# Index scores from split operands one unit earlier, and packed halo heads, in a two-layer streaming encoder on 8 cores

## The chip, the cores and the metric

The kernel runs on one Trainium2 chip, as one program on each of 8 cores. The cores don't exchange data while they run. The metric is the device time of one launch, in microseconds (us), as the slowest of the 8 cores has it.

## What is computed

One inference step of an encoder with two layers, for a prompt of 1024 frames and for 64 sample frames that have 512 frames of cached keys and values behind them. The width is 1024, a head has 64 numbers, and everything is fp32. Cut to what matters here:

```python
def even_project(xn, pos, w_in, ...):        # layer 0
    aq, ak, av, iq, ik, iw, bq, bk, bv = split_cols(xn @ w_in, EVEN_SIZES)
    ...  # rotary and norms; iq: 8 heads of index queries, ik: one index key of 64

def dsa_attention(q, iq, iw, k, v, ik, q_pos, k_pos, topk):              # heads A
    rel = relu(einsum('btnd,bsd->btns', iq, ik))
    score = einsum('btns,btn->bts', rel, iw)
    score = where(admissible, score, -inf)
    sel_score, sel = lax.top_k(score, topk)       # 256 keys (sample: 144)
    ...  # softmax attention of 8 heads over the chosen keys

def band_attention(q, k, v, q_pos, k_pos, n_left, rel_bias, sinks):      # heads B and C
    ...
    p = e / (sum(e) + exp(s - m))                 # C alone has sinks

# layer 0: x += concat(A, B) @ w_out;   layer 1: x += C(16 heads, window 128) @ w_out
# each layer: x += swiglu(rmsnorm(x) @ w_ffn_in) @ w_ffn_out
```

All sub-layers begin with an RMS norm. Beside the hidden states the step returns the new keys and values.

## The kernel before

**Tiles.** Keys lie in 8 slots of 128 frames. A core's own 128 prompt rows are slot 7 (OWN, tile t = 0), its halo is slot 6 (HALO, tile t = 1): on the first core the 64 sample rows, on the others the rows ahead of its own tile, of which layer 1's window needs the last 64. The attention of layer 0 runs for both tiles, that of layer 1 for 128 own rows and 64 halo rows.

**Split products.** Every weight product of fp32 is three products of fp32r operands: w_hi by act_hi, w_hi by act_lo, w_lo by act_hi (L683 to L685). A weight chunk is loaded by SyncE into a ring of four buffers, ScalarE copies it to w_hi (`split_hi`, L405), and GpSimd and VectorE each subtract a share of it for w_lo (L410, VectorE's by `split_lo_rest`). A chunk's buffers come free when the unit that uses it is through.

**Units of layer 0's projection.** TensorE computes 26 units of 8 contraction steps k, three products each: 0 to 7 are index and A keys and A values (ikv) of the eight slots, 8 and 9 the index queries iq (own, halo), 10 to 15 the B keys bk, 16 to 21 the B values bv, 22 and 23 bq, 24 and 25 aq. A unit's squares are ScalarE's (L973), its sums VectorE's (`sums`, L1441), then GpSimd makes the norm factors (L1241 on), and VectorE's `finish` scales and rotates (L1484 to L1511). At the end of unit u TensorE transposes unit u - 2 (`turn`, L649 and L652), and the turned columns are copied: by ScalarE (`turned_out`), or by VectorE for the slots with cached keys (`blend`, L1513), which adds them to what the cache put there. `tr_out` counts these copies.

**Index scores.** 32 pieces (tile, head, group of 512 keys) are made between the projection's products, a pair after each k of units 12 and 13 (`pieces_in`, `FIRST_PIECE_UNIT`). A piece is one fp32 product (`piece`, L655 to L662) of a head's 64 rows; the two of a pair take array rows 0 to 63 and 64 to 127. ScalarE applies relu (L1046), VectorE adds the weighted result to `score` (`weigh`). The first piece waits for `tr_out` up to the halo's queries.

**Search.** The 256th score is found by bisection on 16-bit halves. VectorE's list of items `SEARCH` (`topk_item`, counts at L1404) is dealt out after units (`ITEMS_AFTER`) and in attention steps (`ITEMS_AT_STEP`). For the own tile ScalarE counts (`own_items`, L1002, `OWN_AFTER`) down to bit `OWN_LATE`, and VectorE does the bits below that in the attention.

**Attention.** `PLANS` lists the steps: layer 0 has 16 of two heads (B own 0 to 3, B halo 4 to 7, A halo 8 to 11, A own 12 to 15), layer 1 has 8 of four heads (C own 0 to 3, C halo 4 to 7). A step is logits on TensorE (L760), row maxima on VectorE (L1675), exponentials on ScalarE (L1081), transposes (L788), their copy to PT on ScalarE (L1107) and products with values (L805) one to three steps later. Groups of 8 heads are scaled on VectorE (L1649), split by ScalarE and GpSimd (`out_hi` L1115, `out_lo` L1306), and put into the output projection's operand (in layer 1 by `take_heads`, L1557 to L1567). The output projection (`out_project`, L847) starts on one half of the heads and then waits for all groups. In layer 1 the halo's queries are taken in two halves by `take_queries` (L1535 to L1542).

**Order.** Each engine runs one fixed list. VectorE's for a projection unit is, in the lines that matter here:

```python
if early:                      # opens a pair of ikv units, last unit, or a unit with pieces
    finish(layer, u - 1)
...
sums(layer, u)
if u and not early:
    finish(layer, u - 1)
...
split_lo_rest(dve, ...)        # layer 0: u == 6, then u 7 to 10
blend(layer, u - 2)
topk_items(ITEMS_AFTER.get(u, 0))
```

Of the kernel before, what the change touches and what calls it, by code (L numbers as in the profile page):

```python
# [81 lines left out]
PACKED += [("sinks", 16), ("rank", 2), ("computed", 1)]  # L82
# [20 lines left out]
FIRST_PIECE_UNIT = 12  # L103
# [13 lines left out]
OWN_LATE = 8  # L117
# [16 lines left out]
ITEMS_AFTER = {12: 4, 13: 4, 14: 6, 15: 3, **{u: 10 for u in range(16, 22)}, 22: 3, 23: 3, 24: 3}  # L134
ITEMS_AT_STEP = [1, 5, 6, 6, 5, 5, 5, 5] + [6] * 4
# [3 lines left out]
OWN_AFTER = {13: 1, 14: 1, 15: 1, **{u: 2 for u in range(16, 22)}, 18: 3, 20: 3, 22: 1, 23: 2}  # L139
# [51 lines left out]
def build(nc, a):  # L191
    ctx = ExitStack()
    with ctx:
# [62 lines left out]
        kT_b, iqT, ikT = z("kT_b", [P, 4, B_SLOTS, P], 64), z("iqT", [P, 2, 4, P], 76), z("ikT", [P, SLOTS * P], 80)  # L256
# [372 lines left out]
        def _(pe):  # L629
# [35 lines left out]
            def project(layer):  # L665
                for u, (g, s) in enumerate(UNITS[layer]):
# [1316 lines left out]
```

## Time and profile before

| | |
|---|---|
| median of 3 runs | 747.12 us (746.72 to 747.58) |
| profiled execution | 749.3 us; spans of its cores 740.9 to 747.5 us |
| TensorE (PE) busy on the slowest core | 698.4 us of 747.5 |
| VectorE (DVE), GpSimd (POOL), ScalarE (ACT) busy | 512.2, 489.7, 412.4 us |

All rows are those of the slowest core. PE is TensorE's products, PEld its weight loads, which run beside them. In a timeline row the bracket gives how long the engine sat idle ahead of the instruction, and what released it. A tile like 64*128 behind MATMUL is the array rows by columns that the product uses. The clock column of a stretch is the granted clock of TensorE as a share of full speed: 1.00 is 2.4 GHz, 0.50 is 1.2 GHz. Records of successive products overlap, so the time from one start to the next is what a product costs.

### The profile page before, as it was taken

What the parts mean: (1) busy time and instruction counts of PE and PEld (TensorE: products, weight loads), DVE (VectorE), ACT (ScalarE), POOL (GpSimd) and SP (SyncE); (2) the same over time, 40 slices, a digit from 0 to 9 for tenths busy, and PEclk for the clock granted to TensorE, in tenths of its full rate; (3) what the DMA queues carried; (4) which work ended last, traced back from release to release, by engine and by line L of the source; (5) the groups of instructions that cost most, each with busy time, mean ns of one, the idle gap of its engine ahead of it and who ended that gap; (6) DMA issues with size and microseconds to landing.
All of it is one profiled execution on the core that took longest, in us unless ns stands there. A gap on an engine that the chain in (4) does not pass through costs nothing.

```text
span 747.5 us, 12205 instructions; the slowest of 8 cores (740.9 to 747.5 us)
## 1 busy us (share of the span) xinstructions
PE 698.4 (93%) x4458; PEld 594.2 (79%) x4458; DVE 512.2 (69%) x1021; ACT 412.4 (55%) x688; POOL 489.7 (66%) x503
## 2 busy tenths in 40 slices
PE   1988999999898899999999999999977999999998
PEld 1987746888675667888888888888745999999998
DVE  3776387998898951856656664455688479999642
ACT  5732355796595894644444444445379356565451
POOL 2478711607972641668778868877943279999894
PEclk9999999998998999998999999998969899999999
DMA  8944900008101300745445444565341066775681
GB/s 224 305 150 161 307 1 0 30 1 281 64 1 57 113 2 1 246 154 184 171 174 197 139 154 157 193 209 186 132 155 67 2 225 229 256 251 208 196 246 59
DMA packets 21627, 110.09 MB, mean 147 GB/s; under 512 B 2880, under 2 KB 5184, under 8 KB 12480
## 3 DMA queue, kind: packets, MB, share of 16 engines
q1 hardware_dynamic: 19552, 107.68, 42.7%
q10 hardware_dynamic: 2016, 1.64, 0.7%
q8 instruction: 35, 0.57, 0.3%
q14 instruction: 24, 0.20, 0.1%
HBM read 107.02 MB, written 2.29 MB: 146 GB/s over the span
## 4 chain that ended last, share of the span: by engine, by line
PE 77%; DVE 5%; ACT 4%; POOL 3%; issue 2%; DVEq 0%; ACTq 0%; POOLq 0%
PE s_banks L836 15%; PE bank L836 14%; PE s_banks L837 7%; PE bank L837 7%; PE s_banks L683 4%; PE s_banks L760 4%; PE s_banks L685 4%; PE s_banks L684 4%; PE bank L805 3%; PE bank L788 3%; PE bank L662 2%; PE s_banks L835 2%; POOL w_lo L410 1%; ACT w_hi L405 1%; ACT PT L1107 1%
## 5 line engine op out<-in xcount | busy, mean ns | idle before, releaser
L410 POOL TENSOR_TENSOR w_lo<-raw,w_hi 128x320 fp32r<-128x320 f32 (+6 forms) x323 | 339.2, 1078 | 146.8 <-ACT w_hi L405 144.7
L405 ACT ACTIVATE w_hi<-raw 128x2048 fp32r<-128x2048 f32 (+3 forms) x102 | 175.3, 1719 | 154.1 <-PE s_banks L835 66.7
L410 DVE TENSOR_TENSOR w_lo<-raw,w_hi 128x768 fp32r<-128x768 f32 (+5 forms) x93 | 118.0, 1269 | 35.7 <-ACT w_hi L405 35.7
L836 PE MATMUL s_banks<-xg_hl,w_hi 128*128 128x512 f32 (+1 forms) x420 | 133.2, 374 | 1.9 <-DVE x L1715 1.9
L837 PE MATMUL s_banks<-xg_hl,w_lo 128*128 128x256 f32 (+1 forms) x420 | 109.6, 261 | 0.0
L836 PE MATMUL bank<-h_hl,w_hi 128*128 128x512 f32 (+1 forms) x336 | 104.1, 373 | 0.0
L683 PE MATMUL s_banks<-w_hi,act_hi 128*128 128x512 f32 (+1 forms) x192 | 75.4, 393 | 16.5 <-POOL w_lo L410 16.5
L836 PEld LDWEIGHTS s_banks<-xg_hl,w_hi 128*128 128x128 f32 x420 | 80.2, 191 | 10.0 <-issue 2.0
L837 PE MATMUL bank<-h_hl,w_lo 128*128 128x256 f32 (+1 forms) x336 | 87.2, 259 | 0.0
L837 PEld LDWEIGHTS s_banks<-xg_hl,w_lo 128*128 128x128 f32 x420 | 80.9, 193 | 1.3
L685 PE MATMUL s_banks<-w_lo,act_hi 128*128 128x512 f32 (+1 forms) x192 | 71.9, 375 | 0.0
L684 PE MATMUL s_banks<-w_hi,act_lo 128*128 128x512 f32 (+1 forms) x192 | 71.9, 374 | 0.0
L836 PEld LDWEIGHTS bank<-h_hl,w_hi 128*128 128x128 f32 x336 | 63.5, 189 | 7.4
L837 PEld LDWEIGHTS bank<-h_hl,w_lo 128*128 128x128 f32 x336 | 64.1, 191 | 0.4
L683 PEld LDWEIGHTS s_banks<-w_hi,act_hi 128*128 128x128 f32 x192 | 38.2, 199 | 31.1 <-issue 26.9
L836 PE MATMUL bank<-xg_hl,w_hi 128*128 128x512 f32 (+1 forms) x196 | 62.8, 377 | 0.0
L837 PE MATMUL bank<-xg_hl,w_lo 128*128 128x256 f32 (+1 forms) x196 | 51.3, 262 | 0.0
L1404 DVE TENSOR_SCALAR_CACHE_REDUCE flags<-score,ranking 128x896 bf16<-128x896 int16 (+2 forms) x40 | 46.9, 1172 | 1.2
L1241 POOL TENSOR_SCALAR head_rstd<-head_ss,tok_eps 128x8 f32<-128x8 f32 (+2 forms) x24 | 10.0, 419 | 55.8 <-DVE head_ss L1441 54.7
L1339 POOL TENSOR_TENSOR h_hl<-f_h,h_hl 128x256 fp32r<-128x256 f32 (+1 forms) x44 | 45.8, 1042 | 0.0
L1107 ACT ACTIVATE PT<-bank 128x512 f32<-128x512 f32 (+1 forms) x72 | 33.8, 542 | 16.4 <-PE bank L788 16.3
L685 PEld LDWEIGHTS s_banks<-w_lo,act_hi 128*128 128x128 f32 x192 | 37.7, 196 | 5.4
(214 smaller groups left out, 1474.7 us busy)
## 6 DMA issues: line engine op xcount, KB each, us to landing
raw<-in_w SPq DMA_DIRECT2D x66, 1024.0 KB, 5.4
raw<-in_w SPq DMA_DIRECT2D x32, 704.0 KB, 4.1
x_stage<-in_x_slots SPq DMA_DIRECT2D x8, 512.0 KB, 8.1
raw<-in_w SPq DMA_DIRECT2D x2, 656.0 KB, 11.2
consts<-in_consts SPq DMA_DIRECT2D x1, 1033.5 KB, 14.3
bias<-in_bias SPq DMA_DIRECT2D x1, 1028.0 KB, 7.9
score<-in_a_mask SPq DMA_DIRECT2D x1, 1024.0 KB, 5.2
kT_b<-in_cache_b_kT SPq DMA_DIRECT2D x1, 1024.0 KB, 10.2
```

Source lines behind the costliest of these rows:

```text
L405: act.activation(w_hi[i % RING][:, 0:w], raw[i % RING][:, 0:w], ACT.Copy).then_inc(hi_made, 1)
L410: return eng.tensor_tensor(w_lo[i % RING][:, c0:c1], raw[i % RING][:, c0:c1], w_hi[i % RING][:, c0:c1].bitcast(F32), ALU.subtract)
L683: pe.matmul(out, x_hi(k), hi, start=(k == 0), stop=False)
L684: pe.matmul(out, x_lo(k), hi, start=False, stop=False)
L685: mm = pe.matmul(out, x_hi(k), lo, start=False, stop=(k == KT - 1))
L760: mm = pe.matmul(dst[:, c:c + w], query(job, pair, r), keys(job, pair, r, c // P, w), start=True, stop=True)
L788: mm = pe.transpose(pt_bank(no)[:, P * m:P * m + q], src[0:q, :], ident[0:q, 0:q])
L836: pe.matmul(out[:, 0:2 * n], hi, x_hl[:, :, 0:n], start=first, stop=False)
L837: return pe.matmul(out[:, 0:n], lo, x_hl[:, 0, 0:n], start=False, stop=False)
L1107: act.activation(dst, src, ACT.Copy).then_inc(s.pt_out, 1)
L1339: pool.tensor_tensor(h_hl[:, u, 1, 0:n], f_h[:, u % 2, 0:n], h_hl[:, u, 0, 0:n].bitcast(F32), ALU.subtract).then_inc(h_lo_made, 1)
L1404: ins = dve.tensor_scalar(flags, src, b_, None, ALU.is_ge, ALU.add, accum_out=at_least[:, ts])
```

## The change

- A piece becomes three fp32r products (`two_pieces`): iq_hi by ik_hi, iq_lo by ik_hi, iq_hi by ik_lo, with the two pieces of a pair taking turns. ScalarE's copy of the turned queries is iq_hi, VectorE subtracts iq_lo in `blend`; ScalarE copies all 1024 key columns to ik_hi at unit 10, VectorE subtracts ik_lo at unit 10, in the place of the keys themselves. The first pair waits for ik_lo and the own tile's queries, the seventeenth piece for the halo's.
- Pieces lie between the products of units 11 and 12, a pair after each k.
- iq_hi lies where the cached B values lie later, so their load, which waited for unit 2, now waits for all pieces, ahead of chunk 10 in SyncE's queue; GpSimd's first bias step waits for the pieces too.
- The search is dealt out anew: VectorE's items start after unit 11, ScalarE's own counts after unit 12 and down to bit 6, and VectorE's attention steps have fewer items.
- On VectorE `blend(layer, u - 2)` stands ahead of `split_lo_rest`.
- The halo's 16 heads of 64 rows in layer 1 become 8 of 128 rows: two heads share a tile, so C halo has two steps and one group instead of four and two. Queries, sinks, mask and the taking of heads follow; the output projection waits for the third of four partial results, then for the fourth.

```diff
-FIRST_PIECE_UNIT = 12
+FIRST_PIECE_UNIT = 11
...
-OWN_LATE = 8
+OWN_LATE = 6
...
-ITEMS_AFTER = {12: 4, 13: 4, 14: 6, 15: 3, **{u: 10 for u in range(16, 22)}, 22: 3, 23: 3, 24: 3}
-ITEMS_AT_STEP = [1, 5, 6, 6, 5, 5, 5, 5] + [6] * 4
+ITEMS_AFTER = {11: 4, 12: 4, 13: 6, 14: 6, 15: 3, **{u: 10 for u in range(16, 22)}, 22: 3, 23: 3, 24: 3}
+ITEMS_AT_STEP = [0, 5, 5, 5, 4, 3, 5, 5] + [5] * 4
...
-OWN_AFTER = {13: 1, 14: 1, 15: 1, **{u: 2 for u in range(16, 22)}, 18: 3, 20: 3, 22: 1, 23: 2}
+OWN_AFTER = {12: 1, 13: 1, 14: 2, 15: 1, **{u: 2 for u in range(16, 22)}, 18: 3, 20: 3, 22: 1, 23: 2}
...
-        self.heads = 16 if kind == "C" else 8
+        self.heads = 16 if kind == "C" and t == 0 else 8
...
-        kT_b, iqT, ikT = z("kT_b", [P, 4, B_SLOTS, P], 64), z("iqT", [P, 2, 4, P], 76), z("ikT", [P, SLOTS * P], 80)
+        kT_b, ikT = z("kT_b", [P, 4, B_SLOTS, P], 64), z("ikT", [P, SLOTS * P], 80)
+        iq_hi, iq_lo = z("iq_hi", [P, 2, 4, P], 0, F32R), z("iq_lo", [P, 2, 4, P], 76, F32R)
+        ik_hi, ik_lo = z("ik_hi", [P, SLOTS * P], 102, F32R), z("ik_lo", [P, SLOTS * P], 80, F32R)
...
+        def shared_queries(r):
+            return qT_c[:, 1, 0:512].rearrange("p (a r b) -> p r a b", a=4, r=2)[:, int(r), :, :]
...
+        def shared_rows(job):
...
-            job = plan.jobs[j]
+            job, y = plan.jobs[j], y_of(plan, g)
+            end = column_of(job.t) + P
+            if shared_rows(job):
+                src = y[:, :].rearrange("p (a r b) -> p r a b", a=4, r=2)
+                return [[src[:, r, :, :]] + [o_hl[r][:, :, k, end - SAMPLE:end] for k in range(2)] for r in range(2)]
             dst = o_hl[{"A": 0, "B": 1, "C": i}[job.kind]]
-            n = SAMPLE if job.kind == "C" and job.t else P
-            src = y_of(plan, g)[:, :].rearrange("p (a b) -> p a b", a=4)[:, :, 0:n]
-            end = column_of(job.t) + P
-            return [src] + [dst[:, :, k, end - n:end] for k in range(2)]
+            return [[y[:, :].rearrange("p (a b) -> p a b", a=4)] + [dst[:, :, k, end - P:end] for k in range(2)]]
...
-            sp.wait_ge(unit_mm, 2)
-            sp.dma_start(v_b[:, 0:4, :], a["cache_b_v"]).then_inc(bv_cache_in, 16)
             for i in range(8, OUT[0]):
+                if i == 10:
+                    sp.wait_ge(piece_mm, len(PIECES))
+                    sp.dma_start(v_b[:, 0:4, :], a["cache_b_v"]).then_inc(bv_cache_in, 16)
                 load_chunk(sp, i)
...
-            def piece(i):
-                t, h, c, w = PIECES[i]
-                if i == 0:
-                    pe.wait_ge(tr_out, count_units(turned, 0, last_unit(0, 1)))
-                if i >= 3:
-                    pe.wait_ge(piece_relu, i - 2)
-                r = 64 * (h % 2)
-                pe.matmul(piece_bank(i)[:, 0:w], iqT[r:r + 64, t, h // 2, :], ikT[r:r + 64, c:c + w],
-                          start=True, stop=True).then_inc(piece_mm, 1)
+            def two_pieces(i):
+
+                if i % 16 == 0:
+                    pe.wait_ge(tr_out, count_units(turned, 0, first_unit(0, 1) + i // 16))
+                    pe.wait_ge(ik_lo_made, 1)
+                for part, (iq, ik) in enumerate(((iq_hi, ik_hi), (iq_lo, ik_hi), (iq_hi, ik_lo))):
+                    for j in (i, i + 1):
+                        t, h, c, w = PIECES[j]
+                        if part == 0 and j >= 3:
+                            pe.wait_ge(piece_relu, j - 2)
+                        r = 64 * (h % 2)
+                        mm = pe.matmul(piece_bank(j)[:, 0:w], iq[r:r + 64, t, h // 2, :], ik[r:r + 64, c:c + w],
+                                       start=(part == 0), stop=(part == 2))
+                        if part == 2:
+                            mm.then_inc(piece_mm, 1)
...
-                            mm = pe.transpose(pt_bank(no)[:, P * m:P * m + q], src[0:q, :], ident[0:q, 0:q])
+                            mm = pe.transpose(pt_bank(no)[:, P * m:P * m + P], src, ident[:])
...
-                pe.wait_ge(heads_made, (2, n_groups - 1)[layer])
+                pe.wait_ge(heads_made, (2, 3)[layer])
...
-                pe.wait_ge(heads_made, n_groups)
+                pe.wait_ge(heads_made, 4)
...
+                if name == "iq":
+                    act.activation(dst, src, ACT.Copy).then_inc(iq_hi_made, 1)
+                    return
...
-                    act.activation(dst, src, ACT.Copy, scale=computed[:, 0:1]).then_inc(q_kept, 1)
+                    src = ps.rearrange("p (a b) -> p a b", a=4)[:, :, P - SAMPLE:P]
+                    act.activation(shared_queries(name == "cq1"), src, ACT.Copy,
+                                   scale=computed[:, 0:1]).then_inc(q_kept, 1)
...
+                    if layer == 0 and u == last_unit(0, 0) + 3:
+                        act.wait_ge(tr_out, count_units(turned, 0, last_unit(0, 0)))
+                        act.wait_ge(tok_sum, 4)
+                        act.activation(ik_hi[:], ikT[:], ACT.Copy).then_inc(ik_hi_made, 1)
...
+                    for src, hi, _ in heads_out(plan, g):
+                        act.activation(hi, src, ACT.Copy).then_inc(s.o_hi, 1)
...
+                    for r, (src, hi, lo) in enumerate(heads_out(plan, g)):
+                        pool.wait_ge(s.o_hi, g + 1 + r)
+                        pool.tensor_tensor(lo, src, hi.bitcast(F32), ALU.subtract).then_inc(s.o_lo, 1)
...
+                if name == "iq":
+                    t = TILE_SLOT.index(s)
+                    hi, lo = [q[:, t, :, :].rearrange("p a b -> p (a b)") for q in (iq_hi, iq_lo)]
+                    dve.wait_ge(iq_hi_made, t + 1)
+                    dve.tensor_tensor(lo, turn_bank(layer, v), hi.bitcast(F32), ALU.subtract).then_inc(tr_out, 1)
+                    return
...
-                dst = qT_c[:, 1, 512 * half:512 * half + 512].rearrange("p (a b) -> p a b", a=4)
-                dve.scalar_tensor_tensor(dst[:, :, 0:SAMPLE], ps[:, :, 0:SAMPLE], first_core[:, 0:1],
-                                         dst[:, :, SAMPLE:P], ALU.mult, ALU.add).then_inc(tr_out, 1)
+                dst = shared_queries(half)
+                dve.scalar_tensor_tensor(dst, ps[:, :, 0:SAMPLE], first_core[:, 0:1], dst,
+                                         ALU.mult, ALU.add).then_inc(tr_out, 1)
...
-                dve.wait_ge(asem[1].o_lo, g + 1)
-                end = o_hl[g % 2][:, :, :, N0 - SAMPLE // 2:N0]
                 if g < 2:
+                    dve.wait_ge(asem[1].o_lo, g + 1)
+                    end = o_hl[g][:, :, :, N0 - SAMPLE // 2:N0]
                     dve.tensor_scalar(end, end.bitcast(F32), computed[:, 0:1], None, ALU.mult).then_inc(heads_kept, 1)
                     return
-                dve.wait_ge(heads_kept, g)
-                src = o_hl[g % 2][:, :, :, P - SAMPLE:P - SAMPLE // 2]
-                dve.scalar_tensor_tensor(end, src.bitcast(F32), first_core[:, 0:1], end.bitcast(F32),
-                                         ALU.mult, ALU.add).then_inc(heads_kept, 1)
+                for r in range(2):
+                    dve.wait_ge(asem[1].o_lo, 3 + r)
+                    dve.wait_ge(heads_kept, 2 + r)
+                    end, src = [o_hl[r][:, :, :, c:c + SAMPLE // 2] for c in (N0 - SAMPLE // 2, P - SAMPLE)]
+                    dve.scalar_tensor_tensor(end, src.bitcast(F32), first_core[:, 0:1], end.bitcast(F32),
+                                             ALU.mult, ALU.add).then_inc(heads_kept, 1)
...
+                    blend(layer, u - 2)
                     if layer and u in (1, 2, 4, 5):
                         split_lo_rest(dve, PROJ[1] + 3 + u if u < 3 else OUT[1] + u - 4)
                     if layer == 0 and u == 6:
                         split_lo_rest(dve, 3)
                     if layer == 0 and last_unit(0, 0) <= u < last_unit(0, 0) + 4:
                         split_lo_rest(dve, RING + u - last_unit(0, 0))
-                    blend(layer, u - 2)
+                    if layer == 0 and u == last_unit(0, 0) + 3:
+                        dve.wait_ge(ik_hi_made, 1)
+                        dve.tensor_tensor(ik_lo[:], ikT[:], ik_hi[:].bitcast(F32), ALU.subtract).then_inc(ik_lo_made, 1)
...
-                        sk = neg_sinks[:, 4 * i:4 * i + 4]
+                        sk = neg_sinks[:, 16 * job.t + 4 * i:16 * job.t + 4 * i + 4]
```

## Rows read from the trace of the kernel before

**Rows 1.** Page: busy time by engine (share, instructions); one group of costly instructions.
```profile
PE 698.4 (93%) x4458; PEld 594.2 (79%) x4458; DVE 512.2 (69%) x1021; ACT 412.4 (55%) x688; POOL 489.7 (66%) x503
...
L1404 DVE TENSOR_SCALAR_CACHE_REDUCE flags<-score,ranking 128x896 bf16<-128x896 int16 (+2 forms) x40 | 46.9, 1172 | 1.2
```

**Rows 2.** Stretches: us, busy (x count) PE, PEld, DVE, ACT, POOL, clock, DMA, GB/s.
```profile
90.50:122.00 31.50, 31.46 (x116) 13.00 (x116) 25.35 (x40) 16.24 (x32) 4.11 (x4) 1.00 0.08 31
...
150.00:193.00 43.00, 42.68 (x184) 35.17 (x182) 38.63 (x88) 30.93 (x58) 19.78 (x21) 0.93 0.44 150
...
213.00:235.00 22.00, 17.57 (x127) 13.48 (x125) 21.40 (x46) 15.19 (x37) 12.75 (x12) 0.84 0.12 41
```

**Rows 3.** Timeline, TensorE, unit 10's end and first slots: start, us, line, [idle before <-releaser].
```profile
83.28 0.60 PE L652 MATMUL s_banks<-consts,p_out 128*128 128x128 f32 x4
...
90.55 1.13 PE L662 MATMUL bank<-ikT,iqT 64*128 64x512 f32 x4
...
91.61 0.50 PE L683 MATMUL s_banks<-w_hi,act_hi 128*128 128x512 f32 x1
...
91.94 0.40 PE L684 MATMUL s_banks<-w_hi,act_lo 128*128 128x512 f32 x1
...
92.18 0.40 PE L685 MATMUL s_banks<-w_lo,act_hi 128*128 128x512 f32 x1
...
92.50 1.13 PE L662 MATMUL bank<-ikT,iqT 64*128 64x512 f32 x4
```

**Rows 4.** Timeline, VectorE, units 10 and 12.
```profile
84.11 0.69 DVE L1441 TENSOR_REDUCE head_ss<-p_sq 128x8 f32<-128x512 f32 x1 [6.21 <-ACT p_sq L973]
...
86.89 0.69 DVE L1511 TENSOR_TENSOR p_out<-p_out,bank 128x512 f32<-128x512 f32 x1
...
87.49 0.95 DVE L410 TENSOR_TENSOR w_lo<-raw,w_hi 128x768 fp32r<-128x768 f32 x1
...
107.35 0.68 DVE L1441 TENSOR_REDUCE head_ss<-p_sq 128x8 f32<-128x512 f32 x1
```

**Rows 5.** Timeline, VectorE, TensorE and GpSimd, unit 6.
```profile
61.55 1.22 DVE L410 TENSOR_TENSOR w_lo<-raw,w_hi 128x1024 fp32r<-128x1024 f32 x1
...
63.43 0.44 PE L649 MATMUL s_banks<-consts,p_out 128*64 128x128 f32 x4 [2.57 <-DVE kT_a L1527]
...
63.80 2.38 POOL L410 TENSOR_TENSOR w_lo<-raw,w_hi 128x1024 fp32r<-128x1024 f32 x1
```

**Rows 6.** Stretches, two at a low clock.
```profile
63.90:67.30 3.40, 3.40 (x9) 2.72 (x10) 3.28 (x9) 1.53 (x1) 3.40 (x2) 0.50 0.13 31
...
227.70:234.50 6.80, 6.80 (x34) 5.17 (x35) 6.59 (x16) 1.86 (x5) 2.14 (x3) 0.50 0.31 99
```

**Rows 7.** Layer 0's attention: a stretch of steps 1 to 4, then timeline.
```profile
201.60:215.60 14.00, 13.61 (x120) 10.31 (x117) 13.47 (x37) 13.80 (x35) 12.66 (x15) 1.00 0.01 2
...
220.96 0.93 DVE L1425 TENSOR_SCALAR flags<-score,ranking 128x896 bf16<-128x896 f32 x1
...
227.68 3.24 PE L760 MATMUL s_banks<-kT_b,qT_b 64*128 64x512 f32 x8 [3.59 <-DVE neg_max L1675]
...
258.04 2.28 DVE L1427 TENSOR_TENSOR_SCAN mask_cum<-flags 128x1024 f32<-128x1024 bf16 x1
```

**Rows 8.** Timeline, layer 1's attention.
```profile
545.71 1.08 PE L652 MATMUL bank<-consts,p_out 128*128 128x128 f32 x4 [2.82 <-DVE qT_c L1542]
...
568.97 0.50 ACT L1081 ACTIVATE L<-L,neg_max 128x256 f32<-128x256 f32 x1
...
575.88 0.51 ACT L1081 ACTIVATE L<-L,neg_max 128x256 f32<-128x256 f32 x1
...
583.29 1.12 PE L805 MATMUL bank<-PT,v_c 128*64 128x64 f32 x16
...
584.53 0.69 DVE L1649 TENSOR_TENSOR y<-y,bank 128x512 f32<-128x512 f32 x1 [3.25 <-PE bank L805]
...
586.51 0.48 DVE L1566 SCALAR_TENSOR_TENSOR o_hl<-o_hl,ranking 128x256 fp32r<-128x256 f32 x1 [1.29 <-POOL o_hl L1309]
```

More of the change, by code:

```diff
@@ L535, in act_of @@
             return [lambda k, i=i: xg_hl[:, k, i, r:r + P] for i in range(2)]
-        def queries_of(job):
-            return SAMPLE if job.kind == "C" and job.t else P
         def pt_bank(no):
             return bank((4, 5, 7)[no % 3])
+        def shared_queries(r):
+            return qT_c[:, 1, 0:512].rearrange("p (a r b) -> p r a b", a=4, r=2)[:, int(r), :, :]
         def y_of(plan, g):
             return y_bufs[g % 2 if plan is PLANS[1] else 0]
+        def shared_rows(job):
+            return job.kind == "C" and job.t == 1
         def heads_out(plan, g):
             j, i = plan.groups[g]
-            job = plan.jobs[j]
+            job, y = plan.jobs[j], y_of(plan, g)
[3 more added lines that the diff above has]
+                return [[src[:, r, :, :]] + [o_hl[r][:, :, k, end - SAMPLE:end] for k in range(2)] for r in range(2)]
             dst = o_hl[{"A": 0, "B": 1, "C": i}[job.kind]]
-            n = SAMPLE if job.kind == "C" and job.t else P
-            src = y_of(plan, g)[:, :].rearrange("p (a b) -> p a b", a=4)[:, :, 0:n]
-            end = column_of(job.t) + P
-            return [src] + [dst[:, :, k, end - n:end] for k in range(2)]
+            return [[y[:, :].rearrange("p (a b) -> p a b", a=4)] + [dst[:, :, k, end - P:end] for k in range(2)]]
         def out_chunk_at(layer, n):
@@ L690, in project @@
                         if layer == 0:
-                            for i_ in pieces_in(u, k):
-                                piece(i_)
+                            for i_ in pieces_in(u, k)[0:1]:
+                                two_pieces(i_)
                     if layer == 0 and g == 0 and s % 2 == 0:
@@ L803, in times_values @@
                                 c = (1024 * (n % 2) if job.kind == "C" else 0) + P * (heads_[half] * nb + b)
-                                q = queries_of(job)
-                                mm = pe.matmul(bank(6)[64 * half:64 * half + 64, P * place_:P * place_ + q],
-                                               values(job, pair, half, b), PT[:, c:c + q],
+                                mm = pe.matmul(bank(6)[64 * half:64 * half + 64, P * place_:P * place_ + P],
+                                               values(job, pair, half, b), PT[:, c:c + P],
                                                start=(b == 0), stop=(b == nb - 1))
@@ L1104, in probs_out @@
                         w = P * len(group)
-                        dst, src = [x_[:, c_:c_ + w].rearrange("p (m q) -> p m q", m=len(group))[:, :, 0:queries_of(job)]
-                                    for x_, c_ in ((PT, c), (pt_bank(no), 0))]
-                        act.activation(dst, src, ACT.Copy).then_inc(s.pt_out, 1)
+                        act.activation(PT[:, c:c + w], pt_bank(no)[:, 0:w], ACT.Copy).then_inc(s.pt_out, 1)
                 def inverses_out(g):
@@ L1871, in _shared @@
     d["norm_gain"] = np.ascontiguousarray(np.stack([nm[0], nf[0], nm[1], nf[1]]).reshape(4, KT, P).transpose(2, 0, 1))
-    sink_heads = [2 * s + n % 2 + 8 * (n // 2) for s in range(4) for n in range(4)]
-    d["sinks"] = rows(np.asarray(i["c_sinks"])[0][sink_heads])
+    sink_heads = np.array([2 * s + n % 2 + 8 * (n // 2) for s in range(4) for n in range(4)])
+    upper_rows = 4 * (np.arange(P)[:, None] >= SAMPLE)
+    d["sinks"] = np.ascontiguousarray(np.asarray(i["c_sinks"])[0][
+        np.concatenate([np.broadcast_to(sink_heads, (P, 16)), sink_heads[None, 0:8] + upper_rows], 1)])
     rel = np.clip(np.arange(640 - NB, 640)[None, :] - 512 - np.arange(P)[:, None], -128, 128) + 128
```

14 lines of the change are left out of this document (5 added, 9 removed).

## Prediction

> **What bounds the kernel now.** I read the page first. TensorE is busy for 698 of the 747.5 us, 93% [rows 1]; so a change is worth what it takes from TensorE's stream or puts into it. The page's shares are averages, so I took the busy times by stretch next [rows 2]: in the stretch of the index scores and in the last stretch of layer 0's projection TensorE is busy for 31.46 of 31.50 and 42.68 of 43.00 us, and in the middle of layer 0's attention for only 17.57 of 22.00, while VectorE is at 21.40. Then the timeline, engine by engine, around each place that the change touches.
>
> **Part 1, three products for one.** One slot of the score stretch is three projection products and a pair of score pieces. Slots follow each other every 1.95 us (90.55, 92.50), and the pair holds the array from 90.55 to 91.61, 1.06 us [rows 3]. A pair leaves four records there (x4), two for each piece; the tile column (64*128) shows that a piece uses half of the array's rows, and I read the four in 1.06 us as two pieces side by side. Projection products follow each other every 0.24 us (91.94, 92.18); next to a pair the step is 0.33 (91.61 to 91.94) and 0.32 (92.18 to 92.50) [rows 3], so a change between half and full rows costs about 0.1. I estimate that 0.2 of the pair's 1.06 goes into such loads and changes, as at its rims, and 0.85 into streaming. The new pair is three rounds of the projection's kind, 0.22 each without their gaps: 0.2 + 3 x 0.22 = 0.87 with the rounding. Saved: 0.19 a pair, **3.1 us** for 16 pairs. The trace shows no product of split operands on half the rows, so the bounds are side by side (3.1 saved) and one after the other, 6 x 0.23 + 0.2 = 1.58 a pair, 8 us lost. I take the first; the row on the pieces is the nearest, since it has the same row groups, tiles and banks.
> The Trainium skill, page "TensorEngine Tiling (Array Packing)", section Key Properties, says that tiles in different row groups load weights and multiply independently, and that a change of tiling mode drains the array. By that rule it would be the first bound, with the switches, two a slot as now, at the same price; the trace agrees, with four records in 1.06 us.
>
> **Part 2, pieces one unit earlier.** This costs most, for the operands come late. Unit 10 ends on TensorE at 83.28 [rows 3]. Behind that end stand, in VectorE's order: unit 10's sums (84.11, started by ScalarE's squares), unit 9's rotation, which the order puts behind those sums (to 86.89 + 0.69 = 87.58), and now the low part of unit 8's queries (an operation on 512 columns like the last of the rotation, 0.69: to 88.2), the chunk share (0.95: 89.1) and the low part of the keys, 1024 columns: 1.22 by the share of that width [rows 4, 5], to about 90.3. The first pair waits for that. It stood at 90.55 before and stands at about 90.4 now: no earlier. But before, all of unit 11 and its turn had run by then; now only three of its 24 products have. TensorE stands still from about 84.4 to 90.4, and **5.9 us** of work are pushed back. Queued behind the waiting pair are all later projection products. ScalarE's copies of queries and keys stand behind its squares and are done near 86, hidden behind VectorE's rotation; without that cover they would add about 1.8 us.
> The second half waits again. The eighth pair of a unit is over at 90.55 + 7 x 1.95 + 1.06 = 105.3; the sums behind it run from 107.35 to 108.0 [rows 4], and the low part of unit 9's queries follows, to 108.7. A turn and three products after the pair, at 106.5, TensorE would want the operands: **2.2 us** idle.
> The clock adds to that. A gap of 2.57 us [rows 5] was followed by 3.4 us at a granted clock of 0.50, that is 1.2 instead of 2.4 GHz, and one of 3.59 us [rows 7] by 6.8 us [rows 6]; each 3.4 us cost 1.7. After the first gap I take 2.0 (bounds 0.9 and 3.4), after the second half of 1.7, that is 0.9 (bounds 0 and 1.7). Part 1 and 2 together: 5.9 + 2.2 + 2.9 - 3.1 = **+7.9** (bounds +5.9 and +10). TensorE is full from there to 193 [rows 2], so all of it reaches the attention. VectorE is busy for 25.35 of the stretch's 31.50 us [rows 2], 1.6 a slot, so it comes close to the new 1.76 and doesn't take over.
> On SP's queue the load of the cached values waits for all pieces, and the last two projection chunks queue behind it. The values are wanted four units after the pieces, some 23 us, the chunks at unit 21 and later. Nothing; it would cost what a load takes beyond those 23 us.
>
> **Part 3, blends ahead.** In unit 6 TensorE waits 2.57 us for a blend, and VectorE runs a 1.22 us share right before it [rows 5]. Moved ahead, the wait shrinks by 1.2, and the 3.4 us at 0.50 behind it [rows 6] may go, another 1.7. What is late next is POOL's share of chunk 3, which ends at 63.80 + 2.38 = 66.2 [rows 5]; unit 8 wants it in its middle, and until then TensorE may run up to two us ahead of before. I take **-1.9** (bounds -1.2 and -2.1). In layer 1 the blend passes a share too; it is counted in part 5.
>
> **Part 4, the search.** Twelve items leave VectorE's attention steps, four trips of a count (1.17 us [rows 1]) and two small ones, some 6.5 us. Most buys nothing: in steps 1 to 4 ScalarE is full, 13.80 of 14.00 us [rows 7], and its own count in each step stays. The two counts that it takes over lie in the projection, where it is busy for 30.93 of 43 us [rows 2]. What counts is step 5, where TensorE waits 3.59 us for VectorE. Two items leave that step, the 0.93 us comparison and a small one [rows 7], and with step 4's shorter items the next logits come 1.5 us earlier. The 6.8 us at 0.50 behind the gap [rows 6] may shrink too. But the own tile's last items, a scan of 2.28 us among them [rows 7], now stand ahead of step 11's logits instead of behind them, and leave TensorE some 2 to 3 us without work; its clock may fall there. Bounds -0.5 and -3.5; I take **-2.2**.
>
> **Part 5, packed halo heads.** Layer 1's attention goes from eight steps to six. ScalarE's exponentials of steps 5 and 7 start at 568.97 and 575.88 [rows 8]: 3.5 us a step. Two steps less, the last product with values ends near 583.29 + 1.12 - 7.0 = 577.4. But before, the output projection started right behind that product, on the half of the heads that was ready, and the last group's work (scaling at 584.53 to blend at 587.0 [rows 8], 2.5 us) was hidden behind it. Now the last group holds both halves and those 2.5 us stand open: start at 579.9 instead of 584.4, 4.5 earlier. The two steps that stay work on 128 rows where they worked on 64, which I put at zero, as ScalarE binds them. The blend ahead of the share lets ScalarE's first exponentials start about 0.9 us earlier (TensorE waits 2.82 us for it at 545.71 [rows 8]). The open 2.5 us may drop the clock for the first products of the output projection: +0.6 (a third of 1.7). **-4.8** (bounds -3 and -5.5).
>
> **The sum.** 7.9 - 1.9 - 2.2 - 4.8 = -1.0 us. The profiled execution took 749.3 us, 747.5 of it span; 749.3 - 1.0 = 748.3, and scaled to the median of the runs, 748.3 x 747.12 / 749.3 = **746.1 us**.
>
> **Rivals.** *The stall outweighs* (slower): the same stall, but the attention gives nothing back, since ScalarE binds and the late gap eats step 5's gain (part 4 at 0), the open tail costs the clock (part 5 at -3), part 3 gives -1.2: 7.9 - 4.2 = +3.7, **751**. It decides as soon as parts 3 to 5 give under 7.9 us. For it speaks that three of the gains rest on the clock; against it that two steps of 3.5 us are really gone. *The clock holds* (faster): after the stalls it costs 0.6 instead of 2.9, step 5 gives 3.5, parts 3 and 5 are at their best: 5.6 - 2.1 - 3.5 - 5.5 = -5.5, **741.6**. Against it speaks that both gaps over 2.5 us shown [rows 5, 7] had the clock fall behind them [rows 6]. *Rows not side by side*: part 1 at +8 instead of -3.1, so +10, **757**. Against it stands the pair of 1.06 us [rows 3]. *The change doesn't do what it says* would be the last one, as far as its products are meant to cost less; its other edits can't miss their place in the order.
>
> **How the numbers follow.** Forecast 0.50 (own range 743 to 749.5), stall outweighs 0.22, clock holds 0.20, rows not side by side 0.08. The range takes in the two middle rivals and leaves out the last and the rims of the others: 740.5 to 753. About 0.2%, 1.5 us, is what a measurement can tell from no change. The forecast's half is split 0.18 faster, 0.20 same, 0.12 slower; with the rivals: faster 0.38, same 0.20, slower 0.42. The forecast itself lies inside the 0.2%; the signs of the rivals hold most of the chance, so its own range stands beside.
>
> **What would show it.** In the new profile: TensorE idle for some 6 us in unit 11 with VectorE's key operation as releaser, then about 2 us in unit 12; pairs every 1.76 us; the 2.57 us gap of unit 6 near 1.3; the gap of step 5 near 2; six steps in layer 1's attention and a gap of 2.5 us ahead of its output projection. It is wrong if the first pair starts well before VectorE's key operation would be done by rows 4, if a pair takes over 1.3 us, or if the clock stays at 1.00 behind the gaps.

## The result and the profile after

The changed kernel takes **756.0 us** (median of 4 runs, 755.07 to 756.41) where the kernel before took 747.35 (746.72 to 747.72): 1.0109 times as long, with a 95% interval of 1.0089 to 1.0129. The prediction said 746.1, at most 753.0. The experiments below ran on two chips, and each ratio is to the kernel before on the same chip; there undisturbed executions are compared, and the run with the packed heads alone had only one of these, so its 743.9 us stands without an interval.

The page of the changed kernel, busy time by engine, answers to [rows 1]:

```profile
PE 687.2 (91%) x4422; PEld 587.5 (78%) x4422; DVE 504.0 (67%) x994; ACT 410.6 (55%) x674; POOL 494.3 (66%) x503
```

On these cores TensorE is busy for 11.2 us less, VectorE for 8.2 less, and the span is longer all the same: 753.3 us on the slowest core, 6, in place of 747.5 on core 5. The work became less and the waits more. (Of the 8.7 us between the medians this pair of profiled executions shows 5.8: that of before lay 2 us above its median, that of after 1 us below.) Four rows of the timeline cut the span, the first logits products and the last product with values of layer 0, then the first logits product of layer 1. Before, core 5:

```profile
193.51 1.36 PE L760 MATMUL s_banks<-kT_b,qT_b 64*128 64x512 f32 x8 [0.83 <-ACT qT_b L997]
...
289.53 1.97 PE L805 MATMUL bank<-PT,v_a 128*64 128x128 f32 x32
...
541.75 1.13 PE L760 MATMUL s_banks<-kT_c,qT_c 64*128 64x256 f32 x8
```

After, core 6:

```profile
200.01 1.36 PE L778 MATMUL s_banks<-kT_b,qT_b 64*128 64x512 f32 x8 [0.83 <-ACT qT_b L1018]
...
302.65 1.97 PE L821 MATMUL bank<-PT,v_a 128*64 128x128 f32 x32
...
552.65 0.70 PE L778 MATMUL s_banks<-kT_c,qT_c 64*128 64x256 f32 x4
```

| stretch | before | after | difference | predicted |
|---|---|---|---|---|
| up to layer 0's attention | 193.5 | 200.0 | +6.5 | 7.9 - 1.9 = +6.0 |
| layer 0's attention | 98.0 | 104.6 | **+6.6** | **-2.2** |
| layer 0's output, FFN, layer 1's projection | 250.3 | 248.0 | -2.3 | 0 |
| from layer 1's attention to the end | 205.7 | 200.7 | -5.0 | -4.8 |

So one term of the sum failed, on this pair of cores by 8.8 us. As means over all eight cores the four differences are +6.4, +4.6, -1.9 and -3.8 us: the pair shows the loss in the attention, and the gain in the last row, larger than the mean does.

The -2.3 I put down to the clock and not to the change: in that stretch the kernel before had three times some 15 us at a lower granted clock on that core, one of them in the first row here (the column behind GpSimd's is the clock), and the changed kernel's core had none of these there. The second row is of the same kind and lies ahead of layer 0's attention:

```profile
336.90:352.00 15.10, 15.10 (x79) 13.38 (x78) 10.42 (x18) 6.69 (x9) 12.15 (x14) 0.83 0.56 202
...
175.40:190.50 15.10, 15.10 (x62) 12.55 (x61) 12.51 (x27) 7.13 (x12) 9.66 (x13) 0.81 0.94 334
```

The kernel before with the products alone, an edit that leaves the third stretch as it was, takes 248.0 us there as the mean of its cores, beside 249.3 before and 247.4 after. That fits the reading. The second row bears on the table's first: only cores 4 to 7 of the kernel before have it, and they reach the attention at 191.9 us in the mean, cores 0 to 3 at 188.9, the eight of the changed kernel at 196.8. So the +6.5 is smaller than it would be beside a core without it.

**Units 6 to 12.** TensorE's timeline of the changed kernel, core 6, answers to [rows 3, 5]:

```profile
62.38 0.44 PE L661 MATMUL s_banks<-consts,p_out 128*64 128x128 f32 x4 [1.41 <-DVE kT_a L1556]
...
81.58 0.60 PE L664 MATMUL s_banks<-consts,p_out 128*128 128x128 f32 x4
...
88.62 0.79 PE L678 MATMUL bank<-ik_hi,iq_hi 64*128 64x512 f32 x2 [5.74 <-DVE ik_lo L1654]
...
100.14 0.50 PE L678 MATMUL bank<-ik_hi,iq_hi 64*128 64x512 f32 x2
...
101.94 0.50 PE L678 MATMUL bank<-ik_hi,iq_hi 64*128 64x512 f32 x2
...
108.04 0.76 PE L678 MATMUL bank<-ik_hi,iq_hi 64*128 64x512 f32 x2 [2.03 <-DVE iq_lo L1547]
```

The wait at unit 6 fell from 2.57 to 1.41 us, the first pair waits 5.74 us for the low part of the keys, the seventeenth piece 2.03 us for that of the halo's queries, and slots follow each other every 1.80 us (100.14, 101.94). The chain on VectorE is the one that the prediction added up, and it answers to [rows 4]:

```profile
82.41 0.69 DVE L1464 TENSOR_REDUCE head_ss<-p_sq 128x8 f32<-128x512 f32 x1 [5.93 <-ACT p_sq L989]
...
85.19 0.69 DVE L1534 TENSOR_TENSOR p_out<-p_out,bank 128x512 f32<-128x512 f32 x1
...
85.79 0.68 DVE L1547 TENSOR_TENSOR iq_lo<-s_banks,iq_hi 128x512 fp32r<-128x512 f32 x1
86.39 0.95 DVE L413 TENSOR_TENSOR w_lo<-raw,w_hi 128x768 fp32r<-128x768 f32 x1
87.26 1.22 DVE L1654 TENSOR_TENSOR ik_lo<-ikT,ik_hi 128x1024 fp32r<-128x1024 f32 x1
```

With each wait came 6.8 us at half clock, the first from 1.0 us before the wait ended (windows, same columns as [rows 6]):

```profile
87.60:94.40 6.80, 5.78 (x18) 3.38 (x18) 3.20 (x5) 2.02 (x4) 0.00 (x0) 0.50 0.00 0
108.10:114.90 6.80, 6.80 (x21) 4.00 (x23) 5.19 (x9) 1.96 (x4) 1.71 (x1) 0.50 0.01 2
```

**Layer 0's attention.** TensorE, VectorE and GpSimd in steps 10 to 12, core 6; it answers to [rows 7]:

```profile
257.64 8.38 POOL L413 TENSOR_TENSOR w_lo<-raw,w_hi 128x512 fp32r<-128x512 f32 x4 [1.60 <-ACT w_hi L408]
...
259.51 3.25 DVE L1450 TENSOR_TENSOR_SCAN mask_cum<-flags 128x1024 f32<-128x1024 bf16 x1
...
262.79 2.12 DVE L1452 SCALAR_TENSOR_TENSOR mask_cum<-mask_cum,ranking,score 128x1024 f32<-128x1024 f32 x1
...
264.94 1.63 DVE L1454 TENSOR_SCALAR score<-mask_cum,ranking 128x1024 f32<-128x1024 f32 x1
...
266.50 1.08 DVE L1709 CUSTOM_DVE_ANT_0 L_index<-s_banks,score 128x896 f32<-128x896 f32 x1
...
267.63 4.79 PE L778 MATMUL s_banks<-kT_a,qT_a 64*128 64x512 f32 x8 [3.91 <-DVE neg_max L1709]
```

The own tile's scan, choice and mask take 3.25 + 2.12 + 1.63 = 7.0 us, and only behind them come the row maxima of step 11 that free the banks for step 12's logits. TensorE stands for 3.91 us, and 6.8 us at half clock follow:

```profile
268.50:275.30 6.80, 6.80 (x35) 4.02 (x33) 3.10 (x8) 1.28 (x4) 0.00 (x0) 0.50 0.24 99
```

At step 5 the wait of 3.59 us [rows 7] has become 1.93, and the stretch at half clock behind it 3.4 us in place of 6.8 [rows 6]:

```profile
236.07 2.29 PE L778 MATMUL s_banks<-kT_b,qT_b 64*128 64x512 f32 x8 [1.93 <-DVE neg_max L1709]
```

At the start of the attention TensorE waits 1.54 us, and again 6.8 us at half clock come with it:

```profile
207.16 1.11 PE L805 MATMUL bank<-consts,L 128*128 128x128 f32 x4 [1.54 <-DVE p_out L1531]
```

```profile
207.10:213.90 6.80, 6.06 (x28) 4.08 (x30) 6.05 (x15) 4.71 (x11) 6.80 (x8) 0.50 0.00 0
```

All cores of the changed kernel have this wait; of the kernel before only cores 0 to 3 have it, and not core 5.

**Layer 1's attention**, TensorE, core 6, answers to [rows 8]:

```profile
555.16 0.63 PE L664 MATMUL bank<-consts,p_out 128*128 128x128 f32 x4 [1.38 <-DVE qT_c L1571]
...
560.69 1.11 PE L664 MATMUL bank<-consts,p_out 128*128 128x128 f32 x4 [3.84 <-DVE p_out L1534]
...
586.72 1.09 PE L821 MATMUL bank<-PT,v_c 128*64 128x128 f32 x16
...
590.93 0.39 PE L852 MATMUL s_banks<-o_hl,w_hi 128*128 128x320 f32 x1 [3.12 <-issue]
```

From the first logits product to the end of the last product with values it is 35.2 us (552.65 to 587.81) in place of 42.7 (541.75 to 584.41, [rows 8]); ahead of the output projection stand 3.12 open us.

### The profile page after: what moved, and what is told of

It reads as the page before. It is cut to its first block, busy times and chain, and to the rows that moved or that the text cites. A ratio compares the mean times of both kernels' runs of the same rounds, so it can differ in the third digit from the quotient of the medians.

```text
span 753.3 us, 12082 instructions; the slowest of 8 cores (744.9 to 753.3 us)
## 1 busy us (share of the span) xinstructions
PE 687.2 (91%) x4422; PEld 587.5 (78%) x4422; DVE 504.0 (67%) x994; ACT 410.6 (55%) x674; POOL 494.3 (66%) x503
## 3 DMA queue, kind: packets, MB, share of 16 engines
HBM read 107.02 MB, written 2.29 MB: 145 GB/s over the span
## 4 chain that ended last, share of the span: by engine, by line
PE 54%; ACT 4%; POOL 2%; DVE 2%; issue 2%; DVEq 0%; ACTq 0%; POOLq 0%
PE s_banks L852 14%; PE bank L852 14%; PE s_banks L853 7%; PE bank L853 7%; PE s_banks L851 2%; PE bank L821 2%; PE s_banks L778 2%; ACT w_hi L408 1%; POOL w_lo L413 1%; PE bank L851 1%; PE bank L805 1%; ACT PT L1130 1%; PE s_banks L850 1%; ACT L L1106 1%; PE bank L850 1%
## 5 line engine op out<-in xcount | busy, mean ns | idle before, releaser
L413 POOL TENSOR_TENSOR w_lo<-raw,w_hi 128x320 fp32r<-128x320 f32 (+6 forms) x323 | 354.7, 1126 | 143.8 <-ACT w_hi L408 142.1
L413 DVE TENSOR_TENSOR w_lo<-raw,w_hi 128x768 fp32r<-128x768 f32 (+5 forms) x93 | 114.2, 1227 | 36.5 <-ACT w_hi L408 36.5
L852 PEld LDWEIGHTS s_banks<-xg_hl,w_hi 128*128 128x128 f32 x420 | 79.0, 188 | 10.2 <-issue 2.0
L1264 POOL TENSOR_SCALAR head_rstd<-head_ss,tok_eps 128x8 f32<-128x8 f32 (+2 forms) x24 | 8.1, 337 | 64.7 <-DVE head_ss L1464 63.7
L1427 DVE TENSOR_SCALAR_CACHE_REDUCE flags<-score,ranking 128x896 bf16<-128x896 int16 (+2 forms) x38 | 44.3, 1166 | 1.2
L702 PEld LDWEIGHTS s_banks<-w_hi,act_lo 128*128 128x128 f32 x192 | 38.0, 198 | 4.2
```

Source lines behind the costliest of these rows:

```text
L413: return eng.tensor_tensor(w_lo[i % RING][:, c0:c1], raw[i % RING][:, c0:c1], w_hi[i % RING][:, c0:c1].bitcast(F32), ALU.subtract)
L702: pe.matmul(out, x_lo(k), hi, start=False, stop=False)
L852: pe.matmul(out[:, 0:2 * n], hi, x_hl[:, :, 0:n], start=first, stop=False)
L1427: ins = dve.tensor_scalar(flags, src, b_, None, ALU.is_ge, ALU.add, accum_out=at_least[:, ts])
```

## The experiments

My theory after this reading: the last search items, put ahead of step 11's row maxima, turn part 4 from a gain into a loss; the stalls ahead of the pieces cost what was forecast. Rivals: VectorE's list is too full, so the items cost the same anywhere; or the pieces' waits only move along.

### The last items behind step 11's row maxima

```diff
-ITEMS_AT_STEP = [0, 5, 5, 5, 4, 3, 5, 5] + [5] * 4
+ITEMS_AT_STEP = [0, 5, 5, 5, 4, 3, 5, 5, 5, 5, 2, 5]
```

> The changed kernel with one list altered: steps 10 and 11 of layer 0's attention take 2 and 5 search items, so the own tile's scan, choice and mask come behind step 11's row maxima, as in the kernel before, and the mean of the runs is compared with the changed kernel's 756.0 us. Theory A (the last items in TensorE's path cost the attention its gain): the 3.91 us gap ahead of a logits product of step 12 and most of the 3.4 us of clock loss behind it go, layer 0's attention takes some 98 us instead of 104.6, and the time is 749 to 751 us. Theory B (VectorE's list is full there and the items cost the same wherever they stand, or the stalls ahead of the pieces decide): a gap of the same size comes one step later, the attention stays above 102 us, and the time is 754 us or more.

Measured: ratio 1.0005 (0.9985 to 1.0026), down from 1.0109, by some 7.8 us. VectorE, GpSimd and TensorE, core 0:

```profile
259.03 2.88 DVE L1450 TENSOR_TENSOR_SCAN mask_cum<-flags 128x1024 f32<-128x1024 bf16 x1
...
259.70 3.27 POOL L1332 TENSOR_TENSOR o_hl<-y,o_hl 128x512 fp32r<-128x512 f32 x1
...
261.94 2.12 DVE L1452 SCALAR_TENSOR_TENSOR mask_cum<-mask_cum,ranking,score 128x1024 f32<-128x1024 f32 x1
...
264.09 0.75 DVE L1454 TENSOR_SCALAR score<-mask_cum,ranking 128x1024 f32<-128x1024 f32 x1
...
266.16 3.12 PE L778 MATMUL s_banks<-kT_a,qT_a 64*128 64x512 f32 x8 [0.40 <-DVE neg_max L1709]
```

The wait of 3.91 us is gone, the next one is 0.40, and the attention takes 96 to 98 us on all cores, 97.1 in the mean, where the changed kernel takes 103.5 and the kernel before 98.9. So the place of three instructions in VectorE's list was the price. The mask shows something more: 0.75 us behind GpSimd's last row, 1.63 beside its work.

### GpSimd's shares earlier, the items where the change put them

```diff
-            k = {8: 0, 9: 1, 12: 2, 13: 3}.get(n, -1)
+            k = {7: 0, 8: 1, 12: 2, 13: 3}.get(n, -1)
```

> The changed kernel with the first two chunks of the output projection split one step earlier in layer 0's attention (steps 7 and 8 in place of 8 and 9), so that GpSimd's subtractions end before VectorE's scan, choice and mask of the own tile begin; their place in VectorE's list stays. Theory A (these three take 7.0 us in place of 4.3 because GpSimd works beside them): they fall to 4.3 to 5.5 us, the gap ahead of step 12's logits from 3.9 to 1.5 to 2.5 us, and the ratio to the kernel before from 1.0109 to 1.005 to 1.008. Theory B (they are long for another reason): they stay at 7 us, the gap too.

Measured: ratio 1.0025 (1.0014 to 1.0037). Core 2:

```profile
243.79 10.11 POOL L413 TENSOR_TENSOR w_lo<-raw,w_hi 128x512 fp32r<-128x512 f32 x8 [7.46 <-ACT w_hi L408]
253.87 1.27 POOL L1332 TENSOR_TENSOR o_hl<-y,o_hl 128x512 fp32r<-128x512 f32 x1
...
257.47 2.29 DVE L1450 TENSOR_TENSOR_SCAN mask_cum<-flags 128x1024 f32<-128x1024 bf16 x1
...
259.80 1.28 DVE L1452 SCALAR_TENSOR_TENSOR mask_cum<-mask_cum,ranking,score 128x1024 f32<-128x1024 f32 x1
...
261.12 0.75 DVE L1454 TENSOR_SCALAR score<-mask_cum,ranking 128x1024 f32<-128x1024 f32 x1
...
262.93 2.99 PE L778 MATMUL s_banks<-kT_a,qT_a 64*128 64x512 f32 x8 [1.18 <-DVE neg_max L1709]
```

With GpSimd done the three take 2.29 + 1.28 + 0.75 = 4.3 us, 2.7 less, and TensorE's wait falls by the same 2.7, to 1.18; no low clock follows it, on none of the eight cores. The ratio fell further than to the 1.005 that was expected at best. GpSimd pays too: four of its subtractions take 8.38 us beside the three and 10.11 / 2 = 5.1 without them, and the one of L1332 takes 3.27 us in the run above and 1.27 here. The Trainium skill, page "SBUF — State Buffer", section "SBUF: two separate sides", says that VectorE and GpSimd share a pair of ports as an exclusive lock, held for a whole instruction, against a VectorE operation with two SBUF inputs or in a two-port mode. The rows agree: both sides lengthen.

### The pieces back at units 12 and 13

```diff
-FIRST_PIECE_UNIT = 11
+FIRST_PIECE_UNIT = 12
...
-ITEMS_AFTER = {11: 4, 12: 4, 13: 6, 14: 6, 15: 3, **{u: 10 for u in range(16, 22)}, 22: 3, 23: 3, 24: 3}
+ITEMS_AFTER = {12: 4, 13: 6, 14: 8, 15: 5, **{u: 10 for u in range(16, 22)}, 22: 3, 23: 3, 24: 3}
...
-OWN_AFTER = {12: 1, 13: 1, 14: 2, 15: 1, **{u: 2 for u in range(16, 22)}, 18: 3, 20: 3, 22: 1, 23: 2}
+OWN_AFTER = {13: 1, 14: 2, 15: 2, **{u: 2 for u in range(16, 22)}, 18: 3, 20: 3, 22: 1, 23: 2}
```

> The changed kernel with the score pieces back between the products of units 12 and 13, still as three products of split operands; search items and own counts that stood after unit 11 or 12 go to units 13 to 15, the attention steps keep theirs. Theory A (the stalls are the price of the earlier unit): the waits of 5.74 and 2.04 us in units 11 and 12 are gone, and with them their clock loss of some 5 us; the time is 743 to 746 us, 10 to 13 below the changed kernel. Theory B (the wait is for the chain that makes the low parts, which only moves along): a wait of 2 us or more stands ahead of the first pair in unit 12 too, and the time is 750 us or more.

Measured: 744.7 us, ratio 0.9960 (0.9947 to 0.9972). TensorE, core 0, then the stretch of all pieces:

```profile
88.68 0.50 PE L678 MATMUL bank<-ik_hi,iq_hi 64*128 64x512 f32 x2
...
89.57 0.50 PE L701 MATMUL s_banks<-w_hi,act_hi 128*128 128x512 f32 x1
...
90.46 0.50 PE L678 MATMUL bank<-ik_hi,iq_hi 64*128 64x512 f32 x2
...
256.39 1.14 PE L778 MATMUL s_banks<-kT_a,qT_a 64*128 64x512 f32 x2 [3.91 <-DVE neg_max L1709]
```

```profile
88.70:117.90 29.20, 28.45 (x147) 16.00 (x147) 25.76 (x41) 16.15 (x33) 4.11 (x4) 1.00 0.00 1
```

The first pair waits for nothing, the clock holds, a pair takes 0.89 us (88.68 to 89.57). The 3.91 us of the attention are untouched. On the mean of the cores the attention begins at 187.3 us in place of 196.8. So the earlier unit cost about 1.5%, and the low parts are ready in time one unit later.

### A shorter chain ahead of the first pair

VectorE's list in unit 10 alone; the pieces stay at unit 11.

```diff
-                    early = u and (opens_pair or u == n_units - 1 or layer == 0 and len(pieces_in(u)))
+                    early = u and (opens_pair or u == n_units - 1
+                                   or layer == 0 and (u == last_unit(0, 0) + 3 or len(pieces_in(u))))
...
                     blend(layer, u - 2)
+                    if layer == 0 and u == last_unit(0, 0) + 3:
+                        dve.wait_ge(ik_hi_made, 1)
+                        dve.tensor_tensor(ik_lo[:], ikT[:], ik_hi[:].bitcast(F32), ALU.subtract).then_inc(ik_lo_made, 1)
```

> The changed kernel with VectorE's list in unit 10 reordered: unit 9's rotation ahead of unit 10's sums, and the low part of the keys right behind the queries' low part, ahead of the chunk share. The pieces stay at units 11 and 12. Theory A (the first pair waits for the sum of what stands ahead of the keys' low part in VectorE's list): 2.9 us of rotation and 0.9 of share leave the chain, the gap of 5.74 us ahead of the first pair becomes 2.0 to 2.4, that ahead of the seventeenth piece stays at 2.0, and the ratio to the kernel before falls from 1.0109 to about 1.004 to 1.007. Theory B (the wait is set by ScalarE's copies or the transposes): the gap stays above 4 us and the ratio above 1.008.

Measured: ratio 1.0018 (0.9975 to 1.0061). Core 2:

```profile
80.82 1.06 ACT L1082 ACTIVATE ik_hi<-ikT 128x1024 fp32r<-128x1024 f32 x1
...
81.91 1.47 DVE L1649 TENSOR_TENSOR ik_lo<-ikT,ik_hi 128x1024 fp32r<-128x1024 f32 x1
...
83.53 0.50 PE L678 MATMUL bank<-ik_hi,iq_hi 64*128 64x512 f32 x2 [2.58 <-DVE ik_lo L1649]
```

The wait went from 5.74 to 2.58 us, a little above the expected 2.4: ScalarE's copy of the keys (to 81.88) now starts the last link, and that link took 1.47 us. That the rotation and the share in VectorE's list made up most of the stall is shown. The ratio lies below the 1.004 to 1.007 that were expected, but its interval reaches into them, so the worth of the edit is uncertain.

### Both edits, and then without the packing

The two edits of the first and the third experiment together:

> The changed kernel with both earlier edits: score pieces between the products of units 12 and 13, and the own tile's last search items behind step 11's row maxima. Theory A (the two losses lie in different stretches and add up): about 10 us from the pieces and 6 to 7 from the attention below the changed kernel, so a ratio of 0.985 to 0.99 to the kernel before, 736 to 741 us where that takes 748. Theory B (what one gives the other takes back, as the attention then binds on another engine): a ratio of 0.993 or more, no better than the pieces' edit alone with its 0.996.

Measured: **739.6 us, ratio 0.9881** (0.9860 to 0.9901). The gains nearly add up: 0.0104 + 0.0149 below 1.0109 would be 0.9856. This version beats both kernels. Undoing the packed halo heads in it:

> The kernel of the run with both edits, but with the halo's 16 heads of 64 rows in layer 1 as in the kernel before. Theory A (the packing is worth two steps less the open tail, whatever stands ahead of it): 3 to 5 us slower than the run with both edits. Theory B (the open tail takes it back): within 1 us of it.

Measured: 743.1 us, ratio 0.9932 (0.9913 to 0.9951). The packing is worth 0.5%, some 3.8 us.

### The packing alone

> The kernel before with the packed halo heads of layer 1 alone. Theory A (two steps of 3.5 us go, 2.5 us of the last group's work stand open): the attention of layer 1 is 7 us shorter, the stretch behind it 2.4 us longer, and the time is 742 to 743.5 us. Theory B (the open tail and the clock behind it eat the gain): 745.5 to 747.5 us.

A single run, 743.9 us, beside 746.4 to 749.7 of the kernel before; by itself it settles little. Its trace shows the two sizes on six of its cores: layer 1's attention 35.4 to 36.5 us, and an open 3.12 us ahead of the output projection.

### The products alone

The kernel before with `two_pieces`, its operands and the moved load of cached values, at units 12 and 13:

> The kernel before with the pieces as three products of split operands alone: they stay at units 12 and 13, search, blends and halo heads stay as before. Theory A (a pair costs 0.90 us in place of 1.06 and the low parts are done in time): the stretch from the first to the last piece takes 29.0 to 29.5 us in place of 31.3, no gap over 1 us stands ahead of a pair, and the ratio to the kernel before is 0.996 to 0.999. Theory B (the two more operations of 1 us each on ScalarE and VectorE and the later load of the cached values give it back): ratio 1.000 or more.

Measured: ratio 0.9984 (0.9971 to 0.9997), first to last piece 29.2 us in place of 31.3. So the products themselves are worth 2.1 us in that stretch and 0.16% of the whole (0.03 to 0.29), and it was the earlier unit that turned the first two parts into a loss.

### The blends

Alone on the kernel before:

> The kernel before with the blends ahead of the chunk shares alone. Theory A: the gap of 2.57 us at unit 6 becomes 1.3 to 1.4 and the clock behind it holds in part of the cores, layer 1's exponentials start earlier; 745 to 746.5 us. Theory B (the share of the weight chunk that VectorE now makes later is waited for by TensorE instead): 747 us or more.

Measured: ratio 1.0001 (0.9988 to 1.0014). And undone in the version with both edits:

> The kernel of the run with both edits, with the blends behind the chunk shares again, as in the kernel before. Theory A (the blends ahead are worth the 1.2 us of unit 6 and some clock): 1 to 2 us slower than the run with both edits, ratio 0.989 to 0.991; the gap of unit 6 is 2.6 us again. Theory B (in layer 1 what the first gap gives up the second takes, and the whole is worth nothing): the same within 0.5 us.

Measured: ratio 0.9904 (0.9888 to 0.9921) beside 0.9881 (0.9860 to 0.9901): the intervals overlap, so a gain isn't shown, though the ratio is the one that the first theory expected and seven of eight cores wait some 2.55 us at unit 6 again. The rows above suggest why it is small in layer 1: the first wait falls from 2.82 to 1.38 us, and the second is 3.84 (1.54 on core 5 of the kernel before, 2.95 on core 6).

### GpSimd's shares earlier, with both edits

> The kernel of the run with both edits, and the first two chunks of the output projection split one step earlier as well. Theory A (with the last items behind step 11's row maxima, their length still sets step 13's logits or VectorE's work behind them): 0.5 to 1.5 us faster than the run with both edits, ratio 0.986 to 0.988. Theory B (nobody waits for them any more): the same within 0.5 us, though the scan and the choice are 0.6 and 0.8 us shorter.

Measured: ratio 0.9890 (0.9875 to 0.9905), the same as without. So once the three items stand off TensorE's path, no wait for their length shows in the time.

## Why the prediction was wrong

- **What failed: part 4, the size of the late items.** The text named the mechanism ("the own tile's last items ... now stand ahead of step 11's logits ... and leave TensorE some 2 to 3 us without work; its clock may fall there") and then took -2.2 with bounds of -0.5 and -3.5, which hold step 5's gain and not this loss. Measured on core 6, the loss is 3.91 us of wait, which stands ahead of step 12's logits, and 6.8 us at half clock, another 3.4: 7.3 us. With the three items moved behind step 11's row maxima the mean attention falls from 103.5 to 97.1 us, 1.8 below the kernel before: so their place cost 6.4 us, and the forecast gain of 2.2 was nearly there without it. Two errors met: the loss wasn't carried into the sum, and its 2 to 3 us go by the kernel before, where the three operations took 4.3 us beside an idle GpSimd; now they run beside GpSimd's shares for 7.0. The first rival let this part be 0 at worst; it was +6.6 on this pair of cores, +4.6 in the mean. The +6.6 holds step 5's gain too, 3.59 - 1.93 = 1.7 of wait and as much of clock, and the wait at 207.16 with its clock, which isn't shown to come from the change.
- **Part 2, the waits right, the clock too small.** The gaps were 5.74 and 2.03 us where 5.9 and 2.2 were forecast, and within 0.02 the same on every core. The clock with them cost more: in the two rows above 5.8 us of work and 6.8 us at half clock, 2.9 + 3.4 = 6.3 on core 6 in place of 2.9, beyond the bounds of 3.4 and 1.7 together. Other cores had less behind the second gap, two of them nothing; at the first gap two had 10.2 us at half clock. The first pair was forecast 0.15 us earlier than before and 1.9 more by part 3, at about 88.5, and stood at 88.62. That is luck in part, as is the +6.5 beside +6.0: over the eight cores it starts between 85.8 and 89.4, in the mean at 87.5 in place of 88.5, and the low clock ahead of the attention made core 5 of the kernel before late.
- **Part 1, the mechanism right, the gain too large.** A pair takes 0.89 to 0.90 us, forecast 0.87 and measured before 1.06; the two pieces do run side by side. A slot takes 1.80 us in place of the forecast 1.76, and the products alone shorten the stretch by 2.1 us where 3.1 were forecast. By the rule of the Trainium skill, page "TensorEngine Tiling (Array Packing)", section Key Properties, tiles work independently, and the trace agrees.
- **Part 3, half right.** Unit 6's wait fell by the forecast 1.2 us; the mean start of the first pair moved by 1.0, with part 2's 0.15 in it, so the further 0.7 for the clock isn't seen, and that the edit shortens the whole kernel isn't shown.
- **Part 5, right within its bounds.** Two steps fewer, and 3.1 open us ahead of the output projection where 2.5 were read: -5.0 with all that follows on the slowest core, -3.8 in the mean, forecast -4.8; worth 0.5% in the version with both edits. The 0.9 us that the blend was to give here isn't seen: with the blends alone this stretch takes 206.6 us in the mean, 205.6 before.
- **The rivals.** "The stall outweighs" had the sign and not the size: it gave 751, as it left part 4 at nothing. "The clock holds" failed at the three gaps on which it turned, 5.74, 2.03 and 3.91 us on core 6. "Rows not side by side" came nearest in number, 757, and only by chance: it needs 1.58 us a pair.

Open: why the wait at the start of layer 0's attention stands on every core of the changed kernel and only on cores 0 to 3 of the one before. Cores 4 to 7, without it, are those with the low clock just ahead; no run was made for that.

## What to carry to other kernels

When a list of side work gets shorter, look at what its last, longest items now stand ahead of: fewer items can put them into the path of the engine that binds. Price them by their duration beside what the neighbouring engine does at that time, and charge a named loss in the sum. And an operand that is split late costs the reader's whole queue, so move the reader earlier only after adding up the list ahead of the last split.

## What was unexpected of the hardware

VectorE's scan, choice and mask on 1024 columns took 2.29, 1.28 and 0.75 us alone and 3.25, 2.12 and 1.63 beside GpSimd's fp32 subtractions, which went from 5.1 to 8.4 us for four. The counts on 1024 columns did not change beside the same work: the one at 253.19 ran while GpSimd subtracted (251.06 to 256.04) and took 1.28 us, like the one at 248.88 ahead of them.

```profile
248.88 1.28 DVE L1427 TENSOR_SCALAR_CACHE_REDUCE flags<-score,ranking 128x1024 bf16<-128x1024 f32 x1
...
251.06 4.98 POOL L413 TENSOR_TENSOR w_lo<-raw,w_hi 128x512 fp32r<-128x512 f32 x4 [12.07 <-ACT w_hi L408]
```

```profile
253.19 1.28 DVE L1427 TENSOR_SCALAR_CACHE_REDUCE flags<-score,ranking 128x1024 bf16<-128x1024 f32 x1
```

The three rows are of the changed kernel, core 6. After its wait of 2.0 us the clock fell for 6.8 us on one core, 3.4 on five and not at all on two; with the 1.54 us at the start of the attention it fell on all eight, for 3.4 or 6.8; after the 1.18 us of the run with GpSimd's shares earlier it held on all eight.
